# First norm's weight and bias folded into the modulation as short rows on VectorE, and the residual's product moved into the MLP

## The chip, the cores and the metric

The kernel runs on the 8 cores of one Trainium2 chip, each with its own 64 of the 512 latent tokens (and one neighbour on either side). All cores execute the same program and don't talk to each other. The metric is the device time of the slowest core, in microseconds; before the change its median is 1124.23 us.

## The reference, cut to what matters

One layer of a diffusion trunk: a token mixer, a norm, a gated MLP, a second norm, all in fp32. `mod` are six rows of 2048 numbers that depend on `c` alone.

```python
mod = (jax.nn.silu(c) @ w_ada[layer] + b_ada[layer]).reshape(c.shape[0], 1, N_MOD, D_MODEL)
y, yc = token_mixer(modulate(x, mod, 0), ...)
x = layer_norm(ALPHA * x + mod[..., 2, :] * y, ln1_g[layer], ln1_b[layer])
f = conv_ffn(modulate(x, mod, 3), w_up[layer], ffn_conv_w[layer], ffn_conv_b[layer], w_down[layer])
x = layer_norm(ALPHA * x + mod[..., 5, :] * f, ln2_g[layer], ln2_b[layer])

def modulate(x, mod, i):
    return x * (1.0 + mod[..., i + 1, :]) + mod[..., i, :]
```

With `n` the normalized rows (mean 0, variance 1), `g` and `b` the norm's weight and bias, and `s`, `t` rows 4 and 3 of `mod`, what goes into the MLP is `(n*g + b)*(1+s) + t = n * [g*(1+s)] + [b*(1+s) + t]`. Both brackets are rows of 2048 numbers, the same for every token. The residual of the second norm needs the plain `n*g + b`.

## The kernel before, in words

**Stages on every core, in order.** (1) Modulation rows 0 and 1, the keys' and values' projection; (2) the rest of the combined input projection, with the modulation rows 2 to 5 worked out beside it on VectorE; (3) attention (softmax over six tiles of rows) and mLSTM; (4) the sums over tokens and the values; (5) the output projection, 16 units of weights; (6) the join: gate, residual, first norm, turned for the MLP; (7) the MLP's gate and up projections, 88 units, with a convolution on GpSimd per group of 8; (8) the down projection, 44 units; (9) second norm and output.

**The weight stream.** The weights of (5), (7) and (8) come as 148 units of 1 MB each (`stream`), which SyncE loads in order into a ring of 9, later 10 slots (`fetch_stream`, line 539). A slot is refilled when TensorE has ended the unit that was in it (`unit_done`). Units 0 to 15 are the output projection's; 16 (`GATE0`) is the first of the MLP; unit 25 (`JOIN`) may be loaded once the norm's statistics are there. Of a unit ScalarE makes the high part `s_hi` (line 939), up to three units ahead of TensorE, VectorE the low part `ring_lo` (line 1359), and TensorE multiplies both (line 1889): 12 products for a unit of the output or gate projection, 8 for one of the up projection. In the down projection TensorE reads the slots directly (line 1993).

**The rows.** VectorE sums the products of `w_ada` tile by tile (`add_ada`), TensorE adds over the partitions, and `keep_mod_row` (line 1169) adds the bias and keeps a row as [4 x 512] numbers on four partitions, in `mod_row`. Two such buffers serve three rows and one bias in turn. SyncE writes each row to DRAM (`send_row`) and loads the next bias (`fetch_row`), waiting for the row and for its own transfer, in the middle of the projection's weight loads. Before the output projection it reads the rows back, broadcast to the 66 tokens, into `gate1`, `shift2` and `scale2` (line 606); it also loads the norm's bias `shift_r` (line 601) and weight `gain_r` (line 611) in that form.

**GpSimd.** Beside its DMA issues it forms, on [66 x 2048] tiles while the output projection runs, `scale2+1` (line 662), its product with the bias, the sum with `shift2`, and the product with the weight (all through the helper `tt`, line 657), and reports them as `ln1_ready`. When ScalarE has normalized the rows into `nrm` (line 967), GpSimd multiplies them by `gain_r` and adds `shift_r` (line 657) for the second norm's residual; then it waits for the first convolution of the MLP.

**Engines' order.** Each engine executes its instructions strictly in the order written; waits on semaphores stand in that order too. In the softmax VectorE alternates `top` (maximum) and `scale` (reciprocal, scaling) over the tiles with modulation tiles between (`add_ada_late`).

## Time and profile before

| | us |
|---|---|
| median of 3 runs (lowest, highest) | 1124.23 (1123.88, 1127.14) |
| the profiled execution | 1110.29 |
| its span on the slowest core (core 1) | 1108.7 |
| spans of the eight cores | 1096.9 to 1108.7 |

The profiler records one execution; the page below is that of its slowest core. Section 2 cuts the span into 40 slices of 27.7 us. PE is TensorE, DVE VectorE, ACT ScalarE, POOL GpSimd; each digit is the busy share in tenths (9 is 90% or more), PEclk the clock granted to TensorE in tenths of full speed, DMA the share of the core's 16 DMA engines. Slice 23 begins at 610 us, near the start of the output projection; the join lies in slices 25 and 26, the MLP from 26 on, the down projection from 36 on.

```profile
span 1108.7 us, 12605 instructions; the slowest of 8 cores (1096.9 to 1108.7 us)
PE 908.1 (82%) x4292; PEld 561.5 (51%) x4292; DVE 620.3 (56%) x608; ACT 376.6 (34%) x401; POOL 231.6 (21%) x217
PE   3499896877899798899999687889999889876665
DVE  0223245897467762847655876888877777600003
ACT  0223223331211302323233533577777666500000
POOL 0000011022112220211000450434555444410000
PEclk9999899988899899888899887799999998999998
DMA  8999959399699989665188976399999999999993
GB/s 268 336 325 338 347 186 321 108 318 320 228 320 328 349 302 310 195 204 202 58 276 315 287 239 227 137 337 340 343 338 342 332 336 343 342 335 345 344 334 135
```

### The profile page before, as it was taken

How to read it: one execution, taken by the hardware profiler on the slowest of the kernel's cores; microseconds unless marked ns; L12 is line 12 of the kernel's file. 1: busy time of each engine (PE TensorE's matmuls, PEld its weight loads, DVE VectorE, ACT ScalarE, POOL GpSimd, SP SyncE). 2: the span in 40 equal slices, each digit the busy share in tenths (PEclk: the TensorE clock that was granted, in tenths of full speed). 3: DMA queues.
4: the chain of work that ended last, by engine and by line, in shares of the span. 5: the costliest groups of instructions: out<-in, count | busy, mean ns of one | idle time of the engine just before them, and what ended most of it. 6: DMA issues, size and time to landing. Idle time of an engine off the chain costs nothing.

```text
span 1108.7 us, 12605 instructions; the slowest of 8 cores (1096.9 to 1108.7 us)
## 1 busy us (share of the span) xinstructions
PE 908.1 (82%) x4292; PEld 561.5 (51%) x4292; DVE 620.3 (56%) x608; ACT 376.6 (34%) x401; POOL 231.6 (21%) x217
## 2 busy tenths in 40 slices
PE   3499896877899798899999687889999889876665
PEld 0266572554666684466777344455555555521211
DVE  0223245897467762847655876888877777600003
ACT  0223223331211302323233533577777666500000
POOL 0000011022112220211000450434555444410000
PEclk9999899988899899888899887799999998999998
DMA  8999959399699989665188976399999999999993
GB/s 268 336 325 338 347 186 321 108 318 320 228 320 328 349 302 310 195 204 202 58 276 315 287 239 227 137 337 340 343 338 342 332 336 343 342 335 345 344 334 135
DMA packets 60414, 315.72 MB, mean 285 GB/s; under 512 B 7217, under 2 KB 7865, under 8 KB 36015
## 3 DMA queue, kind: packets, MB, share of 16 engines
q1 hardware_dynamic: 41919, 247.79, 65.9%
q0 software_dynamic: 18432, 67.12, 18.1%
q8 instruction: 36, 0.59, 0.2%
q14 instruction: 27, 0.22, 0.1%
HBM read 314.26 MB, written 0.57 MB: 284 GB/s over the span
## 4 chain that ended last, share of the span: by engine, by line
PE 46%; DMA 28%; DVE 13%; issue 5%; ACT 4%; POOL 1%; SPq 0%; DVEq 0%; POOLq 0%; ACTq 0%
PE ps L1889 15%; DMA ring<-stream 12%; DMA wada<-ada 7%; DVE ring_lo L1359 6%; DMA raw<-z_w 4%; DMA dve_w<-ada 3%; PE ps L1508 3%; PE ps L1543 3%; DVE dve_acc L1136 3%; ACT s_hi L939 3%; PE ps L1517 2%; PE ps L1873 2%; PE ps L1506 2%; PE ps L1542 2%; PE ps L1618 1%
## 5 line engine op out<-in xcount | busy, mean ns | idle before, releaser
L1359 DVE TENSOR_TENSOR ring_lo<-ring,s_hi 128x2048 fp32r<-128x2048 f32 (+1 forms) x107 | 258.0, 2439 | 66.8 <-ACT s_hi L939 66.8
L939 ACT ACTIVATE s_hi<-ring 128x2048 fp32r<-128x2048 f32 (+1 forms) x107 | 197.6, 1862 | 92.9 <-PE ps L1889 81.3
L1889 PE MATMUL ps<-s_hi,x_st 128*128 128x512 f32 (+1 forms) x352 | 144.0, 415 | 32.0 <-DVE ring_lo L1359 31.8
L1889 PE MATMUL ps<-ring_lo,x_st 128*64 128x512 f32 (+1 forms) x352 | 138.6, 404 | 0.0
L1136 DVE SCALAR_TENSOR_TENSOR dve_acc<-dve_w,cT_s,dve_acc 128x1024 f32<-128x1024 f32 x90 | 115.3, 1281 | 21.6 <-DMA dve_w<-ada 17.0
L639 POOL DMA_DIRECT2D dve_w<-ada x96 | 51.3, 535 | 352.1 <-DVE dve_acc L1136 197.1
L1993 PE MATMUL ps<-ring,h_all 128*64 128x512 f32 x352 | 85.3, 610 | 36.6 <-DMA ring<-stream 35.4
L1042 DVE TENSOR_TENSOR w_lo<-raw,w_hi 128x1024 fp32r<-128x1024 f32 x22 | 26.9, 1224 | 146.7 <-ACT w_hi L724 146.7
L1889 PEld LDWEIGHTS ps<-s_hi,x_st 128*128 128x128 f32 (+1 forms) x352 | 59.1, 168 | 79.7 <-issue 53.2
L1405 DVE TENSOR_TENSOR down_sb<-ps,gate 128x512 f32<-128x512 f32 x2 | 1.4, 691 | 130.9 <-PE ps L1993 130.9
L1993 PEld LDWEIGHTS ps<-ring,h_all 128*64 128x64 f32 x352 | 25.1, 138 | 94.6 <-issue 94.4
L1517 PE MATMUL ps<-wada,cpad 128*32 128x512 f32 x256 | 42.3, 738 | 37.1 <-DMA wada<-ada 37.1
L1889 PE MATMUL ps<-s_hi,x_lo 128*66 128x512 f32 x176 | 71.2, 405 | 0.0
L724 ACT ACTIVATE w_hi<-raw 128x1024 fp32r<-128x1024 f32 x22 | 23.2, 1055 | 134.1 <-DMA raw<-z_w 134.1
L1889 PEld LDWEIGHTS ps<-ring_lo,x_st 128*64 128x64 f32 (+1 forms) x352 | 49.1, 140 | 25.0 <-issue 1.8
L1561 PE MATMUL ps<-raw,h_own 128*66 128x512 f32 x96 | 47.8, 629 | 10.0 <-DMA raw<-z_w 6.4
L657 POOL TENSOR_TENSOR conv<-gT,vecs 128x256 f32<-128x256 f32 x11 | 24.6, 2240 | 126.4 <-ACT gT L986 126.4
L1542 PE MATMUL ps<-hT_hi,w_hi 128*128 128x256 f32 x112 | 35.4, 316 | 17.9 <-DVE w_lo L1042 17.9
L1543 PE MATMUL ps<-hT_hi,w_hi 128*128 128x512 f32 x112 | 45.9, 409 | 0.0
L1543 PE MATMUL ps<-hT_lo,w_hi 128*128 128x512 f32 x112 | 45.7, 408 | 0.0
L1543 PE MATMUL ps<-hT_hi,w_lo 128*128 128x512 f32 x112 | 45.2, 404 | 0.0
L657 POOL TENSOR_TENSOR nrm<-nrm,gain_r 66x2048 f32<-66x2048 f32 (+1 forms) x2 | 6.5, 3274 | 173.3 <-ACT nrm L1023 127.2
(281 smaller groups left out, 1671.5 us busy)
## 6 DMA issues: line engine op xcount, KB each, us to landing
ring<-stream SPq DMA_DIRECT2D x148, 1024.0 KB, 17.0
dve_w<-ada POOLq DMA_DIRECT2D x96, 512.0 KB, 7.3
wada<-ada SPq DMA_DIRECT2D x32, 1024.0 KB, 13.8
raw<-z_w SPq DMA_DIRECT2D x56, 512.0 KB, 7.6
late_w<-ada POOLq DMA_DIRECT2D x32, 512.0 KB, 5.2
wv<-w_v SPq DMA_DIRECT2D x16, 512.0 KB, 5.2
xT_s<-xT SPq DMA_DIRECT2D x4, 1536.0 KB, 18.5
xnat_s<-xnat SPq DMA_DIRECT2D x16, 384.0 KB, 7.2
```

The source lines that it names most:

```text
L639: pool.dma_start(dve_w[m % ADA_SLOTS][:], io["ada25"][i, k]).then_inc(dve_w_in[m % ADA_SLOTS], 16)
L657: return nc.gpsimd.tensor_tensor(dst, a, b, op)
L939: nc.scalar.activation(s_hi[:, n % HI, cols], ring[SLOT_OF[n]][:, cols], ACT.Copy).then_inc(s_hi_ready, 1)
L1136: nc.vector.scalar_tensor_tensor(acc[:], w[:], cT[:, k:k + 1], acc[:], ALU.mult, ALU.add)\
L1359: nc.vector.tensor_tensor(ring_lo[SLOT_OF[n]][:, cols], ring[SLOT_OF[n]][:, cols], s_hi[:, n % HI, cols].bitcast(F32), ALU.subtract).then_ ...
L1508: mm = nc.tensor.matmul(ps[:, 2 * p + i, :], lhs, hh[:, kt, CTX:TOK], start=first, stop=last)
L1517: mm = nc.tensor.matmul(ps[32 * k:32 * k + 32, 6, :], cpad[:, 4 * s + k, :], wada[:, s, k, :], start=(s == 0), stop=(s == 3))
L1542: nc.tensor.matmul(ps[:, 2 + x, 0:CTX], lhs, hh[:, kt, 0:CTX], start=first, stop=last)
L1543: mm = nc.tensor.matmul(ps[:, x, :], lhs, hh[:, kt, CTX:TOK], start=first, stop=last)
L1561: mm = nc.tensor.matmul(ps[0:NT, bank, :], h_own[:, flat(kt, NT)], raw[:, n % RAWS, e * 512:(e + 1) * 512], start=(kt == 0), stop=(kt == K ...
L1889: mm = nc.tensor.matmul(dst[0:rows, :], lhs, w[:, cols], start=first and p == 0, stop=last and p == len(stationary) - 1)
L1993: mm = nc.tensor.matmul(ps[r * OWN:(r + 1) * OWN, c, :], h_all[:, f, :], ring[SLOT_OF[n]][:, cols], start=(f == 0), stop=(f == FC - 1))
```

## The change

The norm's weight and bias are loaded as short rows, [4 x 512] on four partitions (`gain_rows`, `shift_rows`), and a third small buffer (`bias5`) takes the last row's bias, so that `mod_row[1]` isn't used twice. VectorE combines the rows in four operations (`fold_rows`) once the last of the three is kept, in the softmax ahead of `scale(1)`. SyncE sends the results in the place of the plain rows 1 and 2, both after the projection; the broadcast loads ahead of the output projection bring them as they are needed by the norm. GpSimd's four operations in the output projection and `ln1_ready` are gone. The broadcast `gain_r` and `shift_r` are only needed for the residual, and are loaded behind stream unit 24; the residual's two operations (`keep_x1`) run on GpSimd ahead of the fourth group's convolution.

```diff
@@ SyncE
-                for i in range(2):
-                    if n == min(ada_done_after(2 * i + 1) + 6, NU - 1):
-                        send_row(i)
-                        fetch_row(i + 2)
+                if n == min(ada_done_after(1) + 6, NU - 1):
+                    send_row(0)
+                    fetch_row(2)
...
             sp.dma_start(wm[:], io["w_m"]).then_inc(mem_in, 16)
+            sp.dma_start(bias5[:], io["bias25"][3]).then_inc(row_in, 16)
+            for dst, row in [(gain_rows, 0), (shift_rows, 1)]:
+                sp.dma_start(dst[:], io["ln"][row].rearrange("(a m) -> a m", m=512)).then_inc(ln1_in, 16)
             sp.wait_ge(arow_sent, 16)
...
-            send_row(2)
+            sp.wait_ge(row_ready, IN_STREAM + 1)
+            sp.dma_start(mod_d[1], mod_row[1][:]).then_inc(row_sent, 16)
+            sp.dma_start(mod_d[2], gain_rows[:]).then_inc(row_sent, 16)
             fetch_stream(3)
...
             sp.dma_start(res[:], io["x_own"]).then_inc(rows_in, 16)
-            sp.dma_start(shift_r[:], io["ln"][1].partition_broadcast(NT)).then_inc(rows_in, 16)
...
                     sp.wait_ge(y_lo_ready, 4)
-                    sp.dma_start(gain_r[:], io["ln"][0].partition_broadcast(NT)).then_inc(fold_in, 16)
...
+                if n == JOIN - 1:
+                    sp.wait_ge(row_ready, IN_STREAM + 2)
+                    sp.dma_start(gain_r[:], io["ln"][0].partition_broadcast(NT)).then_inc(ln1_in, 16)
+                    sp.dma_start(shift_r[:], io["ln"][1].partition_broadcast(NT)).then_inc(ln1_in, 16)
@@ GpSimd
-            pool.wait_ge(rows_in, 16 * 5)
-            own_chain.after(nc.gpsimd.tensor_scalar(scale2[:], scale2[:], 1.0, None, ALU.add))
-            own_chain.after(tt(nrm[:], scale2[:], shift_r[:], ALU.mult))
-            tt(shift2[:], shift2[:], nrm[:], ALU.add).then_inc(ln1_ready, 1)
-            pool.wait_ge(fold_in, 80)
-            tt(scale2[:], scale2[:], gain_r[:], ALU.mult).then_inc(ln1_ready, 1)
-
-            pool.wait_ge(n_ready, 1)
-            own_chain.after(tt(nrm[:], nrm[:], gain_r[:], ALU.mult))
-            tt(nrm[:], nrm[:], shift_r[:], ALU.add).then_inc(x1a_ready, 1)
+            def keep_x1():
+                pool.wait_ge(n_ready, 1)
+                pool.wait_ge(ln1_in, 16 * 4)
+                own_chain.after(tt(nrm[:], nrm[:], gain_r[:], ALU.mult))
+                tt(nrm[:], nrm[:], shift_r[:], ALU.add).then_inc(x1a_ready, 1)
...
             for j in range(CT):
+                if j == 3:
+                    keep_x1()
                 pool.wait_ge(gT_kept, j + 1)
@@ VectorE
+            def fold_rows():
+                dve.wait_ge(row_ready, IN_STREAM)
+                dve.wait_ge(ln1_in, 32)
+                scale = mod_row[0]
+                own_chain.after(nc.vector.tensor_scalar(scale[:], scale[:], 1.0, None, ALU.add))
+                own_chain.after(nc.vector.tensor_tensor(shift_rows[:], shift_rows[:], scale[:], ALU.mult))
+                nc.vector.tensor_tensor(gain_rows[:], gain_rows[:], scale[:], ALU.mult)
+                nc.vector.tensor_tensor(mod_row[1][:], mod_row[1][:], shift_rows[:], ALU.add).then_inc(row_ready, 1)
...
             for i in range(len(TILES)):
+                if i == 1:
+                    fold_rows()
                 scale(i)
...
-            dve.wait_ge(ln1_ready, 2)
```

VectorE and TensorE wait for four instead of five loads of rows ahead of the join, TensorE for four of the small tables' loads, and the waits on the count of rows that stand behind `keep_mod_row5` go up by one.

## Rows read from the trace of the kernel before

**Rows 1.** The cores view: span and mean granted clock.
```profile
core 4: 1107.6 us, clock 0.938
```

**Rows 2.** Busy time by stretch: from:to, length, engines, clock, DMA share, GB/s.
```profile
653.00:660.00 7.00, 4.73 (x12) 2.58 (x12) 6.53 (x3) 0.66 (x1) 0.00 (x0) 0.61 0.40 152
...
706.00:713.00 7.00, 5.36 (x12) 2.63 (x12) 7.00 (x2) 0.56 (x1) 5.13 (x1) 0.53 0.20 84
...
720.00:730.00 10.00, 8.49 (x40) 5.28 (x39) 9.62 (x5) 7.92 (x6) 0.00 (x0) 1.00 1.01 333
```

**Rows 3.** Timeline of TensorE in the output projection: start, length, operation, [idle before, releaser].
```profile
618.65 0.66 PE L1889 MATMUL ps<-s_hi,y_hi 128*66 128x512 f32 x1 [1.49 <-DVE ring_lo L1359]
...
623.80 0.40 PE L1889 MATMUL ps<-s_hi,y_hi 128*66 128x512 f32 x1
...
637.63 0.66 PE L1889 MATMUL ps<-s_hi,y_hi 128*66 128x512 f32 x1 [3.73 <-DVE ring_lo L1359]
...
660.43 4.06 PE L1927 MATMUL ps<-res,alpha_id 66*66 66x512 f32 x8
```

**Rows 4.** Timeline of GpSimd, 600 to 730 us.
```profile
624.70 5.67 POOL L662 TENSOR_SCALAR scale<-scale 66x2048 f32<-66x2048 f32 x1 [100.98 <-DMA scale<-mod_d]
630.52 4.71 POOL L657 TENSOR_TENSOR nrm<-scale,shift_r 66x2048 f32<-66x2048 f32 x1
...
646.35 6.63 POOL L657 TENSOR_TENSOR scale<-scale,gain_r 66x2048 f32<-66x2048 f32 x1
699.15 5.44 POOL L657 TENSOR_TENSOR nrm<-nrm,gain_r 66x2048 f32<-66x2048 f32 x1 [46.17 <-ACT nrm L967]
704.73 6.40 POOL L657 TENSOR_TENSOR nrm<-nrm,shift_r 66x2048 f32<-66x2048 f32 x1
```

**Rows 5.** Timeline of VectorE in the same stretch.
```profile
630.71 4.57 DVE L1401 TENSOR_SCALAR alpha_id<-ident 66x66 f32<-66x66 f32 x1
...
697.85 2.28 DVE L1359 TENSOR_TENSOR ring_lo<-ring,s_hi 128x2048 fp32r<-128x2048 f32 x1
700.92 16.77 DVE L1359 TENSOR_TENSOR ring_lo<-ring,s_hi 128x2048 fp32r<-128x2048 f32 x4 [0.79 <-ACT s_hi L939]
```

**Rows 6.** Timeline of VectorE, the up units of the MLP's third group.
```profile
788.64 9.44 DVE L1359 TENSOR_TENSOR ring_lo<-ring,s_hi 128x2048 fp32r<-128x2048 f32 x4 [1.03 <-ACT s_hi L939]
```

**Rows 7.** The chain that ended last: start, length, operation.
```profile
664.48 13.77 PE ps L1889 x60
...
700.39 2.96 PE ps L1889 x12
```

**Rows 8.** Timeline of TensorE of core 4: unit 2's first product, the residual's.
```profile
619.62 0.67 PE L1889 MATMUL ps<-s_hi,y_hi 128*66 128x512 f32 x1 [1.51 <-DVE ring_lo L1359]
...
657.12 3.60 PE L1927 MATMUL ps<-res,alpha_id 66*66 66x512 f32 x8
```

**Rows 9.** Timeline of SyncE's DMA issues: the loads of units 27, 29 and 32.
```profile
703.41 0.33 SPq L557 DMA_DIRECT2D ring<-stream  x1
...
716.57 0.33 SPq L557 DMA_DIRECT2D ring<-stream  x1
...
723.70 0.33 SPq L557 DMA_DIRECT2D ring<-stream  x1
```

**Rows 10.** GpSimd's timeline; then loads issued from 785 us (core 1), 775 (core 2).
```profile
801.62 2.39 POOL L657 TENSOR_TENSOR conv<-gT,vecs 128x256 f32<-128x256 f32 x1 [10.09 <-ACT gT L986]
...
ring<-stream SPq DMA_DIRECT2D x4, 1024.0 KB, 13.3
...
ring<-stream SPq DMA_DIRECT2D x8, 1024.0 KB, 11.0
```

**Rows 11.** Timeline of VectorE in the softmax.
```profile
439.14 0.68 DVE L1169 TENSOR_TENSOR mod_row<-ps,mod_row 4x512 f32<-4x512 f32 x1 [0.73 <-PE ps L1618]
...
449.79 0.96 DVE L1260 TENSOR_REDUCE stat<-ps 106x1 f32<-106x768 f32 x1 [0.91 <-PE ps L1721]
```

**Rows 12.** Timeline of TensorE in the input projection.
```profile
364.18 3.51 PE L1579 MATMUL ps<-zq,raw 128*128 128x96 f32 x16 [4.59 <-ACT qn L787]
```

15 lines of the change are left out of this document (9 added, 6 removed).

## Prediction, with its whole working

> **What bounds the kernel now.** I read the cores view first. The span of 1108.7 us is that of the slowest core, 1, but core 4 takes 1107.6 [rows 1]; a gain must therefore be worked out for more than one core.
>
> Then the busy time in stretches. From 720 us on the DMA engines are busy throughout (1.01, 333 GB/s), while in 706 to 713 us they are busy for 0.20 and in 653 to 660 us for 0.40 of the time [rows 2]; the slices of the page show the same up to the last one. Every stream unit is 1.05 MB and all have to come through. So the end of the kernel is the moment from which the stream flows without a gap, plus bytes over rate: whatever is gained before that moment reaches the end in full, and whatever an engine loses after it costs nothing as long as transfers are still queued. The question is thus what keeps the stream from flowing between 620 and 720 us.
>
> The stream stops because its slots are full, and they are full because TensorE stands. The timeline of TensorE in the output projection shows four gaps, the longest of 3.73 us, ended by VectorE's `ring_lo` (line 1359) [rows 3]. The first product behind it takes 0.66 us, one in the flow 0.40 [rows 3], and the granted clock of 653 to 660 us, behind another gap, is 0.61 [rows 2]: the engine runs near its lower level, 1.2 GHz, behind a long gap, and at 2.4 GHz elsewhere.
>
> VectorE is late because of GpSimd. GpSimd runs its four row operations from 624.70 to 652.98 us [rows 4]. In that time even a 66x66 scaling of the identity takes 4.57 us on VectorE [rows 5]. Undisturbed, a `ring_lo` takes 2.28 us [rows 5]. A tiny operation that lasts about as long as one of GpSimd's (4.71 us for the one that runs then [rows 4]) says that VectorE waits for GpSimd's whole instruction. The same is seen behind the join: GpSimd's two residual products run from 699.15 to 711.13 us [rows 4] and four `ring_lo` take 16.77 us [rows 5] where four in the steady loop take 9.44 [rows 6].
>
> **Removed: the three GpSimd products and the scaling in the output projection.** Sixty products, five units, take 13.77 us without a gap [rows 7]: 2.75 us a unit. The first disturbed stretch reaches from unit 2 to unit 10. Unit 2 runs at the low clock for an earlier reason, 5.15 us from its first product to unit 3's [rows 3], and stays so. Undisturbed, VectorE needs 2.28 us a unit, less than TensorE's 2.75, so the nine units take 5.15 + 8 x 2.75 = 27.2 us. Core 1 took 660.43 - 618.65 = 41.8 us [rows 3], a loss of 14.6. Core 4 took 657.12 - 619.62 = 37.5 us [rows 8], a loss of 10.3. The two differ by how GpSimd's instructions fall between VectorE's. The wait for GpSimd's results before the norm is free today: GpSimd is done at 652.98 and VectorE comes to it at 684.7.
>
> Can the stream feed the faster stage? Unit 15's slot is freed by unit 6, near 635 us. A unit transfers in 1.05 MB / 333 GB/s = 3.15 us; with the four ahead of it unit 15 would be in before 650, and ScalarE first wants it when unit 12 is done, near 655. So all 14.6 (10.3) count. The two broadcast loads that leave this stretch (0.54 MB each, 3.2 us together) only help.
>
> **Moved: the residual's product.** Behind the join the stall disappears. Unit 17 ends at 703.41 us, unit 22 at 723.70 (a slot is refetched as its unit ends) [rows 9]: 20.3 us. Undisturbed they are two gate units of 2.96 us [rows 7] and three up units at VectorE's 9.44/4 = 2.36 us [rows 6]: 13.0 us. The slot of unit 19 is refetched at 716.57 [rows 9] and would be at 703.41 + 2 x 2.96 = 709.3: **7.2 us**, and this is the gain of the stream, as from there it has no gap.
>
> The product now runs before the fourth convolution. GpSimd idles 10.09 us there [rows 10], and the product takes 5.44 + 6.40 = 11.8 us [rows 4]. VectorE and TensorE lose the same 7.2 us there as they lose now; the two engines contend wherever the product is put. What hides it is the queue: at that point a unit lands 13.3 us after its issue on core 1, and 11.0 us on core 2 [rows 10]. A lone unit, issued at 703.41 [rows 9], is in by 707.4 to 708 (0.20 of the 7 us from 706 on is 1.4 us [rows 2]), some 4.5 us after, 1.4 beyond its own transfer. So at least 11.0 - 1.4 = 9.6 us of work are queued against a stop of 7.2 us. I cost it at nothing; with that cover gone it costs 7.2 us. GpSimd's convolution starts about 2 us later, as TensorE's does, at no cost. The LN rows are now loaded behind unit 24, in the join, where the stream waits for the norm anyway: 1.08 MB, 3.2 us, inside a stretch that is idle until unit 16 ends.
>
> The Trainium skill (SBUF — State Buffer, "SBUF: two separate sides") speaks against this part: VectorE and GpSimd share one port pair, whoever starts first holds it for the whole instruction, and the other "fully blocks". By that rule the moved product stalls VectorE exactly as before; the 4.57 us of the 66x66 operation [rows 5] agree. Taken alone it would make the move worth nothing and leave the time at the first rival's; that the stream's queue covers it is this trace's part.
>
> **Added: four short operations on VectorE in the softmax.** A [4 x 512] add out of PSUM takes 0.68 us [rows 11]. One scalar operation and three products come to at most 4 x 0.68 = 2.7 us, and below that to nothing where VectorE idles; the same 512 columns put them near the upper end: 2.5. They stand ahead of the second scaling, near 448 us. VectorE idles 0.91 us ahead of 449.79 [rows 11] and is full behind it, and the probabilities lead the way to the next stage, so 2.5 - 0.9 = **1.6 us** are lost (0 to 2.7). Behind the waiting engine stand the next maximum and the late modulation tiles. The two small loads it waits for are issued near 410 us, 38 us before their use.
>
> **Changed: SyncE's queue.** One of three row round trips inside the projection goes: SyncE waits for the row, and then for its transfer, before it fetches on. ScalarE gets `raw` late and TensorE stands 4.59 us behind it [rows 12]. But that stretch moves its bytes at 0.9 to 1.0 of the DMA engines and waits for the modulation tiles too, so I take **0.5 us** gain (0 to 4.6). The two rows' send now waits for the folded rows, some 13 us later than now; behind it on SyncE stands stream unit 3, which has to wait for the first head's products until 481 us in any case. Three loads of 8 KB ahead of `arow` cost nothing.
>
> **Sum.** Core 1: 14.6 + 7.2 - 1.6 + 0.5 = 20.7, so 1088.0 us. Core 4: 10.3 + 7.2 - 1.1 = 16.4, from 1107.6: 1091.2 us. Core 4 is the slowest then, and the span falls from 1108.7 to 1091.2, by **17.5 us**. The profiled execution takes 1110.3 us with what lies around its span; the median of the runs is 1124.2. The difference, 14 us, is one between executions and none of the change's, so 1124.2 - 17.5 = **1106.7 us**.
>
> **The rivals.**
> First, the queue doesn't cover the moved product, as the stream is not yet behind when it starts earlier. For it: the cover is 9.6 us against 7.2 on core 2, a thin margin. Against: 13.3 on core 1. Then 7.2 comes back: 1113.9 us.
> Second, the out stage's gain turns into a wait for the stream. For it: seven units pass while their slots are freed one by one. Against: in 653 to 660 us the DMA engines idle for more than half the time [rows 2], and no gap of TensorE in this stage is ended by a transfer. What is left is 7.2 - 1.1 = 6.1: 1118.1 us.
> Third, the change doesn't do what it says: VectorE's slow operations come from something that stays (the transfers into SBUF), and only the 1.6 us of short operations shows: 1125.8 us, no change that can be told. Against: 16.77 us for four operations with the DMA at 0.20.
> Fourth, the other side: VectorE blocks in the softmax for its two small loads, as SyncE issues them behind the last projection unit and the queue is served in order. Each us past 448 is one of the end's. It decides from 17.5 us late, at 465 us. Should the rows only land with stream unit 3 (issued 481), 33 us are lost and the time is 1140 us. Against: they are issued in front of `arow`, which is there in time now.
>
> **How the numbers follow.** My forecast has 0.70, with an own range of 1099 (the hindered cores' 20.7 and the 4.6 of the projection) to 1113; the first rival 0.12, the second 0.09, the third 0.06, the fourth 0.03. The range of 1098 to 1115 takes in the forecast and the first rival, 0.82. About 0.3% (3.4 us) is what can be told from no change: faster 0.91, same 0.06, slower 0.03.
>
> **What would show it.** In the profile after: no GpSimd operation between 600 us and the first convolution; each `ring_lo` of the output projection near 2.28 us; no gap of TensorE over 1.5 us from unit 3 to unit 15, which takes 27 us up to the residual's product; the stream without a gap from unit 16's end on; two slow GpSimd operations ahead of the fourth convolution, VectorE and TensorE stopped there by some 7 us while DMA stays at 0.99; four short VectorE operations of 2 to 2.7 us in the softmax. A DMA share under 0.9 at the fourth convolution would be the first rival, gaps of TensorE ended by ScalarE's wait for `ring` the second. The prediction is wrong if the stretch before the softmax, which I leave all but unchanged, moves.

## The result, and the profile after

| | before | after |
|---|---|---|
| median, lowest to highest, of 4 runs each (us) | 1124.06, 1119.88 to 1127.14 | 1106.11, 1097.46 to 1122.53 |
| the profiled execution (us) | 1110.29 | 1107.65 |
| its span, slowest core (us) | 1108.7 (core 1) | 1106.1 (core 2) |

The ratio of the times is 0.9845, with a 95% interval of 0.9807 to 0.9884: 17.4 us faster (13.0 to 21.7), where 17.5 was forecast. The slowest run after, 1122.53 us, in which four cores have a granted clock of 0.88 and the others 0.94, is not in the ratio. The two profiled executions differ by 2.6 us only. The one of before was far below its median, and the one of after spent 5.0 and 4.0 us more than before's in the two stretches ahead of the softmax (table below). In two further profiles of the same kernel the first of these stretches is 0.9 and 1.0 us longer than before's, the second 0.2 and 2.3. So whole spans say little here, and what follows goes stage by stage.

From the page of the changed kernel, slowest core (the eight spans are 1083.9 to 1106.1 us), 40 slices of 27.7 us:

```profile
POOL 0000011022112220021000000035855544410000
...
DMA  8999969399799999677359899699999999999993
GB/s 271 327 330 330 334 213 313 97 299 311 232 289 303 307 286 294 222 223 232 115 168 295 258 321 321 224 335 346 339 332 341 323 334 345 336 337 344 339 339 115
```

GpSimd's 4 and 5 in slices 23 and 24 of before and its 4 in slice 26 are zeros, and slice 29 has an 8 for its 5: the moved product. The DMA digits of slices 24 to 26 are 9, 9, 6 where before has 7, 6, 3, with 321, 321 and 224 GB/s against 239, 227 and 137. The stage in which the stream used to stop moves near the rate of the MLP.

The output projection on TensorE (timeline of core 2: start, length, operation, [idle before, releaser]); the first row is unit 2's first product, the second the residual's:

```profile
633.95 0.66 PE L1907 MATMUL ps<-s_hi,y_hi 128*66 128x512 f32 x1 [1.51 <-DVE ring_lo L1378]
...
661.48 3.60 PE L1945 MATMUL ps<-res,alpha_id 66*66 66x512 f32 x8
```

661.48 - 633.95 = 27.5 us, against 41.8 on the slowest core of before [rows 3] and 37.5 on core 4 [rows 8]. In the same stretch (windows: from:to, length, engines, clock, DMA share, GB/s):

```profile
637.00:661.00 24.00, 24.00 (x100) 14.04 (x99) 19.63 (x13) 15.57 (x9) 0.00 (x0) 0.95 0.93 322
...
706.00:713.00 7.00, 7.00 (x31) 4.28 (x29) 5.54 (x3) 5.38 (x4) 0.00 (x0) 1.00 0.92 316
```

From 637 us on TensorE is busy for 24.00 of 24 us: behind unit 2 no product waits for VectorE, nor for a transfer. The granted clock is 0.95 to 1.00 where [rows 2] have 0.61 and 0.53, and the DMA share 0.93 and 0.92 where they have 0.40 and 0.20. On VectorE:

```profile
643.63 0.19 DVE L1420 TENSOR_SCALAR alpha_id<-ident 66x66 f32<-66x66 f32 x1
644.31 2.29 DVE L1378 TENSOR_TENSOR ring_lo<-ring,s_hi 128x2048 fp32r<-128x2048 f32 x1 [0.49 <-ACT s_hi L946]
...
700.63 2.29 DVE L1378 TENSOR_TENSOR ring_lo<-ring,s_hi 128x2048 fp32r<-128x2048 f32 x1 [0.78 <-ACT s_hi L946]
```

The 66x66 scaling takes 0.19 us where it took 4.57 [rows 5], and behind the join VectorE waits for ScalarE between its operations, where four of them took 16.77 us in one block [rows 5]. SyncE issues the loads of units 27 and 32 (timeline of its queue; the start of a group of two is the earlier load's):

```profile
703.96 3.10 SPq L559 DMA_DIRECT2D ring<-stream  x2
...
716.65 2.54 SPq L559 DMA_DIRECT2D ring<-stream  x2
```

Unit 27's load leaves at 703.96, unit 32's at 716.65: 12.7 us, where 13.0 were forecast and [rows 9] have 20.3. So far the trace reads as forecast. What it doesn't show as forecast is the softmax (VectorE's timeline):

```profile
461.96 0.41 DVE L1189 TENSOR_SCALAR mod_row<-mod_row 4x512 f32<-4x512 f32 x1
...
465.26 0.95 DVE L1277 TENSOR_REDUCE stat<-ps 106x1 f32<-106x768 f32 x1
...
472.43 0.96 DVE L1277 TENSOR_REDUCE stat<-ps 104x1 f32<-104x768 f32 x1 [2.47 <-PE ps L1739]
```

The four new operations run from 461.96 to 464.47, where the second tile's reciprocal begins: 2.51 us, the price assumed, and nothing stands ahead of them for the two small loads: the fourth rival is out. The next maximum (465.26) waits for nothing, so the idle 0.91 us of [rows 11] is used up as forecast. But ahead of the last maximum VectorE now idles 2.47 us for TensorE's scores. TensorE in that stretch tells why; first before (core 1), then after:

```profile
449.61 0.76 PE L1731 MATMUL ps<-ident,prob 106*128 106x106 f32 x6
450.21 1.88 PE L1720 MATMUL ps<-zkv,qt 128*104 128x512 f32 x4
```

```profile
465.60 1.29 PE L1749 MATMUL ps<-ident,prob 106*128 106x106 f32 x6 [1.95 <-DVE prob L1285]
466.69 2.96 PE L1738 MATMUL ps<-zkv,qt 128*104 128x512 f32 x4
```

Before, TensorE goes through this stretch without a gap. After, it waits 1.95 us for the second tile's probabilities, whose scaling stands behind the four operations, and the transposition and the scores behind the gap are slower, 1.29 for 0.76 and 2.96 for 1.88 us. Together 1.95 + 0.53 + 1.08 = 3.6 us; counted from the second tile's maximum (444.69 before, 458.66 after), the last one (454.88 and 472.43) comes 3.6 us later.

The wait is the same on every core, the slowness behind it is not. In the three profiles of the changed kernel TensorE waits 1.94 or 1.95 us there on all 24 cores. On 9 of them the four products behind take 1.88 us, as before, and the softmax stage of the table below is 2.0 us longer (17.2 for 15.3); on 15 they take 2.8 to 3.5 us, and the stage is 3.6 us longer on 13 and 5.0 on two. Core 1 of the first profile is one of the 9. The window around its four products, which start at 457.64 us, and the one around those of core 2:

```profile
457.00:461.00 4.00, 3.93 (x14) 1.79 (x15) 3.66 (x6) 1.65 (x4) 0.53 (x1) 1.00 0.23 90
```

```profile
466.00:470.00 4.00, 4.00 (x11) 1.82 (x10) 3.63 (x6) 1.64 (x4) 0.81 (x2) 0.64 0.23 59
```

The granted clock is 1.00 on the one and 0.64 on the other, which is 1.2 GHz for most of the window, behind the same wait. In the same 4 us it is 1.00 on all 9 and 0.57 to 0.70 on the 15. Why it falls on some cores only stays open.

The product in its new place (GpSimd, core 2; its second operation, at 791.18, takes 6.42 us):

```profile
784.42 6.61 POOL L666 TENSOR_TENSOR nrm<-nrm,gain_r 66x2048 f32<-66x2048 f32 x1
```

VectorE in the second profile of the same kernel, core 0, where the six `ring_lo` beside the product stand in one row:

```profile
766.28 23.01 DVE L1378 TENSOR_TENSOR ring_lo<-ring,s_hi 128x2048 fp32r<-128x2048 f32 x6 [1.03 <-ACT s_hi L946]
```

Windows of that core:

```profile
770.00:780.00 10.00, 4.75 (x17) 2.59 (x16) 10.00 (x3) 4.40 (x4) 9.86 (x2) 0.89 0.99 347
```

And its stream loads issued from 755 to 770 us, then those from 775 to 795 (count, KB, us from issue to landing):

```profile
ring<-stream SPq DMA_DIRECT2D x5, 1024.0 KB, 12.9
...
ring<-stream SPq DMA_DIRECT2D x4, 1024.0 KB, 6.6
```

The product's two operations take 13.0 us beside VectorE's, and six `ring_lo` take 23.0, where six of the steady loop's 2.36 us [rows 6] take 14.2: VectorE loses 8.8 us, not 7.2. Two of the six carry it, one for each of GpSimd's operations:

```profile
771.23 6.66 DVE L1378 TENSOR_TENSOR ring_lo<-ring,s_hi 128x2048 fp32r<-128x2048 f32 x1
```

The one behind it, at 777.81, takes 6.65 us; the other four take 2.28 to 2.83. Behind the join of the kernel before there are two as well, of 5.82 and 6.62 us, in the block of four of [rows 5]. TensorE is busy for less than half of 770 to 780 us while the DMA engines stay at 0.99. The landing time falls from 12.9 to 6.6 us: the queue pays for the stop, and some 2 us of it are left over a lone unit's 4.5. The stream sees the stop as late loads. The last one ahead of it and the second behind it, and the time that the last one ahead takes to land:

```profile
773.62 0.33 SPq L559 DMA_DIRECT2D ring<-stream  x1
...
787.64 0.33 SPq L559 DMA_DIRECT2D ring<-stream  x1
```

```profile
ring<-stream SPq DMA_DIRECT2D x1, 1024.0 KB, 14.4
```

Two loads leave in 14.0 us, 7.7 more than two transfers of 3.15 us take, and 14.4 - 4.5 = 9.9 us are queued ahead. On all 24 cores of the three profiles the stop is 7.7 us by this measure, and the last load ahead of it lands after 12.3 to 15.5 us, which leaves 7.8 to 11.0.

All stages, as a mean over the eight cores, each between the starts of two marking operations, one profiled execution per kernel (the kernels are told below):

```
stage (us)                    before move quarter fold  after again  no-   double j=1   late-  third  round- late, late,
                                     only rows    only               prod. prod.        fold          trip   j=5   spread
start to first row kept       243.9  244.1  246.2 244.9 248.9 244.8 244.5  246.0  247.2 245.0  244.9  245.2  244.9 244.3
from there to first scores    184.7  183.7  187.9 186.3 188.7 184.9 186.1  186.5  187.3 186.6  187.0  190.4  186.1 186.1
last row kept to last scores   15.3   15.3   15.3  18.0  18.1  18.4  18.6   18.1   18.3  15.3   18.7   18.5   15.2  15.3
hid to residual's product      41.1   39.7   29.9  28.5  28.3  28.5  28.2   30.2   30.0  29.8   28.4   28.4   28.0  28.5
to the norm                    35.9   36.1   37.0  35.5  35.7  35.6  35.7   36.6   36.5  36.3   35.4   35.8   35.6  35.6
norm to the first up unit      29.7   21.9   29.9  30.6  22.0  21.9  21.9   22.2   22.3  22.3   22.0   21.9   21.8  22.0
to the last join              369.1  370.8  370.7 369.1 373.1 371.4 370.9  384.5  379.1 372.8  371.4  371.8  370.5  370.6
```

The second row ends with the first scores of the softmax; the 9.4 us from there to the last row kept, the same in all, are left out. In the fourth row `hid` is the last transposition of the hidden rows, just ahead of unit 2. The first up unit is marked by ScalarE's first `usb`, the last join by TensorE's last `down_sb` product, 12.1 or 12.2 us ahead of the end in all. Also left out are the stretches between the softmax and the output projection, 161.6 us before and 159.1 to 162.9 in the others. The changed kernel's three profiles (after, again, third) against before: +2.8 to +3.4 in the softmax (forecast +1.1 to +1.6), -12.6 to -12.8 in the output projection (forecast -14.6 and -10.3 for two cores), -7.7 or -7.8 behind the join (-7.2), and +2.3 (+4.0 in the first) to the last join (0).

### The profile page after: what moved, and what is told of

It is laid out like the page before. It is cut to its first block, busy times and chain, and to the rows that moved or that the text cites. A ratio compares the mean times of both kernels' runs of the same rounds, so it can differ in the third digit from the quotient of the medians.

```text
span 1106.1 us, 12605 instructions; the slowest of 8 cores (1083.9 to 1106.1 us)
## 1 busy us (share of the span) xinstructions
PE 910.1 (82%) x4292; PEld 569.5 (51%) x4292; DVE 610.7 (55%) x612; ACT 377.1 (34%) x401; POOL 208.4 (19%) x213
## 4 chain that ended last, share of the span: by engine, by line
PE 48%; DMA 27%; DVE 11%; issue 5%; ACT 4%; POOL 2%; SPq 1%; DVEq 0%; POOLq 0%; ACTq 0%
PE ps L1907 15%; DMA ring<-stream 12%; DMA wada<-ada 7%; DMA raw<-z_w 5%; DVE ring_lo L1378 4%; PE ps L1561 4%; PE ps L1526 3%; PE ps L1535 2%; ACT s_hi L946 2%; PE ps L1891 2%; DVE dve_acc L1143 2%; PE ps L1524 2%; PE ps L1560 2%; PE ps L1579 2%; DMA dve_w<-ada 2%
## 5 line engine op out<-in xcount | busy, mean ns | idle before, releaser
L1378 DVE TENSOR_TENSOR ring_lo<-ring,s_hi 128x2048 fp32r<-128x2048 f32 (+1 forms) x107 | 251.1, 2372 | 60.3 <-ACT s_hi L946 60.2
L1143 DVE SCALAR_TENSOR_TENSOR dve_acc<-dve_w,cT_s,dve_acc 128x1024 f32<-128x1024 f32 x90 | 115.2, 1280 | 28.5 <-DMA dve_w<-ada 23.9
L1535 PE MATMUL ps<-wada,cpad 128*32 128x512 f32 x256 | 41.8, 731 | 38.7 <-DMA wada<-ada 38.7
L1560 PE MATMUL ps<-hT_hi,w_hi 128*128 128x256 f32 x112 | 37.6, 335 | 16.4 <-DVE w_lo L1049 16.4
L1561 PE MATMUL ps<-hT_hi,w_hi 128*128 128x512 f32 x112 | 49.2, 440 | 0.0
L1561 PE MATMUL ps<-hT_lo,w_hi 128*128 128x512 f32 x112 | 49.2, 439 | 0.0
L1561 PE MATMUL ps<-hT_hi,w_lo 128*128 128x512 f32 x112 | 49.0, 437 | 0.0
L1143 DVE SCALAR_TENSOR_TENSOR dve_acc<-late_w,cT_s,dve_acc 128x1024 f32<-128x1024 f32 x30 | 38.4, 1281 | 7.3 <-DMA late_w<-ada 5.6
```

Of the source, the lines that this page charges most:

```text
L1143: nc.vector.scalar_tensor_tensor(acc[:], w[:], cT[:, k:k + 1], acc[:], ALU.mult, ALU.add)\
L1378: nc.vector.tensor_tensor(ring_lo[SLOT_OF[n]][:, cols], ring[SLOT_OF[n]][:, cols], s_hi[:, n % HI, cols].bitcast(F32), ALU.subtract).then_ ...
L1535: mm = nc.tensor.matmul(ps[32 * k:32 * k + 32, 6, :], cpad[:, 4 * s + k, :], wada[:, s, k, :], start=(s == 0), stop=(s == 3))
L1560: nc.tensor.matmul(ps[:, 2 + x, 0:CTX], lhs, hh[:, kt, 0:CTX], start=first, stop=last)
L1561: mm = nc.tensor.matmul(ps[:, x, :], lhs, hh[:, kt, CTX:TOK], start=first, stop=last)
```

## The experiments

Each comparison is with the kernel before on the same chip, in the same rounds. The runs came in three groups: the record names chip 14 for the first and the second (from the doubled product to the late fold, and the quarter rows) and chip 3 for the third. In the second the granted clocks were lower, 0.89 to 0.92 for most cores, with the kernel before too (0.91 on the mean against 0.92 and 0.93 in the others), so stages are compared with care across groups. The profile of the kernel before belongs to none of them.

**The changed kernel again,** for its stages in another execution and as the mark for the others.

> The changed kernel once more, unaltered, as the yardstick on this chip and for the scatter between executions. My theory: 1.5% faster than before (17 to 18 us). Within the trace, TensorE's stretch from unit 2 to the residual's product takes 27 us on every core (before: 36 to 42), and unit 17's end to unit 22's takes 13 us (before: 20). Rival (the first profile of the changed kernel showed its output projection begin some 10 us later than before): if the later begin belongs to the change, it is there again, 8 us or more after the scores of the softmax's first tile or ahead of them; if it is scatter, it is not.

1098.39 us against 1118.29, ratio 0.9822 (0.9785 to 0.9859). The stages repeat, but for the first two and 1.7 us to the last join, so most of the extra time ahead of the softmax in the first profile belonged to that execution.

**The move alone:** the kernel before, with the residual's product ahead of the fourth convolution.

```diff
-            pool.wait_ge(n_ready, 1)
-            own_chain.after(tt(nrm[:], nrm[:], gain_r[:], ALU.mult))
-            tt(nrm[:], nrm[:], shift_r[:], ALU.add).then_inc(x1a_ready, 1)
...
             for j in range(CT):
+                if j == 3:
+                    pool.wait_ge(n_ready, 1)
+                    own_chain.after(tt(nrm[:], nrm[:], gain_r[:], ALU.mult))
+                    tt(nrm[:], nrm[:], shift_r[:], ALU.add).then_inc(x1a_ready, 1)
```

> The kernel before with one part of the change alone: the residual's two GpSimd operations stand ahead of the fourth convolution. The four GpSimd operations of the output projection stay. My theory: the stall behind the join (7.2 us) goes and is covered by the stream's queue in its new place: 7 us faster than before (ratio 0.9935). Rival, the queue doesn't cover it: no change. Second rival, VectorE's slow operations don't come from GpSimd: no change, and no stall of TensorE at the fourth convolution.

0.9946 (0.9914 to 0.9978), 6.0 us where 7 were expected. The stage behind the join falls from 29.7 to 21.9 us, the stretch to the last join grows by 1.7, and the others move by at most 1.4.

**The fold alone:** the changed kernel with the product ahead of the first convolution, where before it stood in effect.

```diff
-                if j == 3:
+                if j == 0:
                     keep_x1()
```

> The changed kernel with the residual's two GpSimd operations back behind the join (ahead of the first convolution). My theory: the output projection takes 27 us up to the residual's product, the stall behind the join is back: 10 us faster than before (ratio 0.991), 7 us slower than the changed kernel. Rival, the stretch behind the join has slack of its own: as fast as the changed kernel.

0.9899 (0.9866 to 0.9932). The output projection takes 28.5 us, the stage behind the join 30.6 (0.9 more than before), the softmax 18.0, and the stretch to the last join 369.1, as before. VectorE's timeline behind the join (core 6) shows the block of [rows 5] again:

```profile
693.93 16.80 DVE L1378 TENSOR_TENSOR ring_lo<-ring,s_hi 128x2048 fp32r<-128x2048 f32 x4 [0.78 <-ACT s_hi L946]
```

Of 1118.29 us the ratios make 6.0 us for the move and 11.3 for the fold, 17.3 together, against 19.9 for both (interval 15.8 to 24.0): the two parts add up. Together with the stages this puts each saving where the prediction had it: the third rival is out.

**Shorter row operations:** the kernel before, GpSimd's four operations on 512 of 2048 columns, the others stay uncombined. As many instructions, in the same place.

```diff
+            q = slice(0, 512)
-            own_chain.after(nc.gpsimd.tensor_scalar(scale2[:], scale2[:], 1.0, None, ALU.add))
+            own_chain.after(nc.gpsimd.tensor_scalar(scale2[:, q], scale2[:, q], 1.0, None, ALU.add))
...
-            tt(scale2[:], scale2[:], gain_r[:], ALU.mult).then_inc(ln1_ready, 1)
+            tt(scale2[:, q], scale2[:, q], gain_r[:, q], ALU.mult).then_inc(ln1_ready, 1)
```

> The kernel before with its four GpSimd operations of the output projection on the first 512 of the 2048 columns only (the other columns of the norm's rows stay uncombined). Same number of operations, same waits, a quarter of the length. My theory (VectorE waits for a whole GpSimd instruction, so their length counts): TensorE's stretch from unit 2 to the residual's product falls from 41 us to 29 to 31 on the mean of the cores, and 9 to 11 us are gained. Rival, their number counts or the row transfers slow VectorE: 38 to 41 us, no gain.

0.9931 (0.9903 to 0.9958), 7.7 us (4.7 to 10.9) where 9 to 11 were expected, and the output projection takes 29.9 us: 11.2 of the 12.8 us that leaving the operations out gives (41.1 to 28.3). In its own group the three kernels without any of the operations take 29.8 to 30.2 us, so next to nothing is left of their cost. GpSimd, and then VectorE, core 1:

```profile
641.09 2.26 POOL L657 TENSOR_TENSOR nrm<-scale,shift_r 66x512 f32<-66x512 f32 x1
```

```profile
642.13 1.27 DVE L1402 TENSOR_SCALAR alpha_id<-ident 66x66 f32<-66x66 f32 x1
```

The 66x66 scaling ends at 643.40 and the GpSimd operation beside it at 643.35. In [rows 4, 5] the ends are 635.28 and 635.23. The small operation lasts until GpSimd's whole instruction is over, whatever its length, and takes 0.19 us where there is none. VectorE's loss thus grows with GpSimd's elements, and is not a fee per instruction. The Trainium skill (SBUF — State Buffer, "SBUF: two separate sides") says that whichever of the two engines starts first holds the shared port pair for its instruction; these ends agree.

**The product taken out:** one column instead of 2 x 2048.

```diff
-                own_chain.after(tt(nrm[:], nrm[:], gain_r[:], ALU.mult))
-                tt(nrm[:], nrm[:], shift_r[:], ALU.add).then_inc(x1a_ready, 1)
+                tt(nrm[:, 0:1], nrm[:, 0:1], shift_r[:, 0:1], ALU.add).then_inc(x1a_ready, 1)
```

> The changed kernel without the residual's product: the two [66 x 2048] GpSimd operations ahead of the fourth convolution are replaced by one on a single column, so the residual of the second norm lacks weight and bias. It shows what the product costs in its new place. My theory: nothing, the time is the changed kernel's within 2 us, though TensorE's stop of some 7 us at the fourth convolution is gone. Rival (the queue doesn't cover it): up to 7 us faster than the changed kernel.

0.9847 (0.9809 to 0.9885), beside 0.9822 with the product: nothing is gained by leaving it out, though the intervals of the times would still allow some 3 us. From the first up unit to the last join it takes 370.9 us, against 371.4 with it. Its loads issued from 775 to 795 us (core 2):

```profile
ring<-stream SPq DMA_DIRECT2D x7, 1024.0 KB, 14.8
```

They land after 14.8 us, with the product after 6.6 (core 0, above): the 8 us are in the queue and not in the time. The first rival is out. The same run shows that of the +2 us to the last join in the table, 1.8 us are there without the product too (370.9 against 369.1). In the kernels without the product behind the join, TensorE comes to the first up unit 7.8 us earlier, while the bytes of the stream gain 7.2 to 7.6 (20.3 - 12.7), so a part of what the join gives may be paid back to the stream. The fold alone, which leaves the join as it was, has 369.1 as before, so the 1.8 us come with the move; the rest of them isn't explained by these runs.

**How thin is the cover?** The stop doubled, with two idle products in front:

```diff
+                own_chain.after(tt(shift2[:], nrm[:], gain_r[:], ALU.mult))
+                own_chain.after(tt(shift2[:], nrm[:], shift_r[:], ALU.add))
                 own_chain.after(tt(nrm[:], nrm[:], gain_r[:], ALU.mult))
```

> The changed kernel with the residual's product doubled at the fourth convolution: two further [66 x 2048] GpSimd operations on the same inputs write a tile that nobody reads. My theory, the stop is hidden by what is queued on the stream there: without the product a unit lands 14.4 us after its issue, some 13 us of work; one product stops TensorE for 7.5 us and costs 0.5 to 1.5, two stop it for 15 and cost 3 to 5 us more than one: from the end of unit 22 to the last join 375 to 377 us (changed kernel 371.4 to 373.1, without product 371.0). Rival A, the stream hides any stop, as it has its own rate: no more than 1 us above one product. Rival B, nothing is hidden: 7 us more than one product.

0.9962 (0.9944 to 0.998) at 1116.18 us: most of the change's gain is gone. To the last join it takes 384.5 us, 13.1 more than with one product in the first group and 11.7 more than with one in the same group (372.8, late fold, below), where 3 to 5 us were expected. VectorE, core 0:

```profile
778.44 36.59 DVE L1380 TENSOR_TENSOR ring_lo<-ring,s_hi 128x2048 fp32r<-128x2048 f32 x8 [1.19 <-ACT s_hi L948]
```

Windows of that core:

```profile
800.00:810.00 10.00, 5.03 (x19) 2.63 (x18) 10.00 (x3) 3.92 (x3) 9.86 (x3) 0.83 0.39 120
810.00:820.00 10.00, 8.94 (x31) 5.46 (x32) 7.43 (x3) 2.61 (x3) 9.41 (x6) 0.83 0.66 232
```

Its last load ahead of the stop, issued at 786.05 us:

```profile
ring<-stream SPq DMA_DIRECT2D x1, 1024.0 KB, 13.2
```

Eight `ring_lo` take 36.6 us, 17.7 more than 8 x 2.36. The queue holds 13.2 - 4.5 = 8.7 us of work on this core, so some 9 us should be lost here. The DMA engines are at 0.39 and 0.66 once the queue is used up, which is (0.61 + 0.34) x 10 = 9.5 us of transfer time lost. The stretch to the last join shows 11.7 us as a mean; the 2 us beyond stay open. A cost of 3 to 5 us would have taken a queue of 13 to 15 us, so a doubled stop is far past the edge and not just past it.

**The product earlier,** ahead of the second convolution:

```diff
-                if j == 3:
+                if j == 1:
                     keep_x1()
```

> The changed kernel with the product ahead of the second convolution instead of the fourth, 46 us earlier, where a unit lands some 8 to 10 us after its issue and less is queued. My theory: the stop of 7.5 us uses the queue up, and 1 to 2 us more are lost than at the fourth (in front of the first convolution it was 7 to 8 us more). Rival: the place doesn't matter once the stream flows; same time as the changed kernel.

0.9921 (0.9894 to 0.9949), 379.1 us to the last join: 6.3 us more than with the product ahead of the fourth in the same group (372.8, late fold), where 1 to 2 were expected. VectorE, core 7:

```profile
739.38 16.97 DVE L1378 TENSOR_TENSOR ring_lo<-ring,s_hi 128x2048 fp32r<-128x2048 f32 x4 [1.24 <-ACT s_hi L946]
```

Windows of that core:

```profile
740.00:750.00 10.00, 4.14 (x10) 2.06 (x8) 10.00 (x2) 3.48 (x4) 9.65 (x2) 0.66 0.98 363
750.00:760.00 10.00, 7.80 (x32) 4.86 (x33) 7.50 (x4) 3.98 (x3) 0.78 (x1) 0.83 0.41 146
```

Its last load ahead of the stop and the second behind it, and how long the first of them takes to land:

```profile
740.46 0.33 SPq L559 DMA_DIRECT2D ring<-stream  x1
...
756.81 0.33 SPq L559 DMA_DIRECT2D ring<-stream  x1
```

```profile
ring<-stream SPq DMA_DIRECT2D x1, 1024.0 KB, 10.6
```

So 6 us are queued. VectorE loses 7.5 us in four operations, but two loads take 16.35 us to leave, 10.0 more than their transfers: for the stream the stop is longer here than at the fourth convolution. On the eight cores it is 9.7 to 11.0 us against 7.7, and the load ahead of it lands after 9.2 to 11.4 us against 12.3 to 15.5. TensorE is at 0.66 and 0.83 of its clock in these windows, so it frees the slots more slowly; whether that is all of the difference isn't shown. The transfers then fall to 0.41 for one window, 5.9 us lost. The first rival's mechanism is real, and 6.3 us is near its price of 7.2; in the place of the change it doesn't happen. Stop less queue would make some 4 us, as a mean over the cores, so the rule gets the direction and not the size.

**The fold behind the softmax:** the four short operations after the last late modulation tiles.

```diff
             for i in range(len(TILES)):
-                if i == 1:
-                    fold_rows()
...
                 add_ada_late(m)
+            fold_rows()
```

> The changed kernel with the four short VectorE operations behind the softmax, where VectorE waits for the mLSTM's first head (5.7 to 8.6 us of idle time), rather than ahead of the second tile's scaling. My theory: the softmax is as short as before (15.3 us from the last row to the last scores, 18.1 to 18.5 in the changed kernel) and 2.5 to 3 us are gained on the changed kernel. Rival, the later send of the rows holds up SyncE's loads of stream unit 3 and of the values' weights, and the gain is given back there.

0.9855 (0.9819 to 0.989); no run of the changed kernel stands beside it in this group, so its 2.5 to 3 us are shown by the stages alone. The softmax takes 15.3 us on every core, as in the kernel before, 3 less than in the changed one, and the stretches behind it nothing more. VectorE, core 5; the last scores again come after 0.38 us, and the short operations, from 489.96 to 492.54 us, now stand ahead of a wait of 4.76 us for TensorE:

```profile
461.75 0.96 DVE L1277 TENSOR_REDUCE stat<-ps 104x1 f32<-104x768 f32 x1 [0.38 <-PE ps L1738]
...
497.30 0.95 DVE L1321 SCALAR_TENSOR_TENSOR expo<-ps,expo 66x768 f32<-66x768 f32 x1 [4.76 <-PE ps L1828]
```

So the cost of the four operations is that of their place: all of it in the softmax, nothing some 28 us later. The moved product is only just covered here: on this core the DMA engines are at 0.76 from 790 to 800 us, which is 2.4 us of transfers lost.

**The row's round trip put back:** SyncE waits for the fourth row and sends it, inside the projection's loads.

```diff
+                if n == min(ada_done_after(3) + 6, NU - 1):
+                    sp.wait_ge(row_ready, 4)
+                    sp.dma_start(mod_d[1], mod_row[1][:]).then_inc(trip, 16)
+                    sp.wait_ge(trip, 16)
```

> The changed kernel with the second row round trip put back into SyncE's queue inside the projection (wait for row 3, write it to DRAM, wait for the transfer, then fetch on; the row is overwritten later). It undoes the one part of the change that takes waits from SyncE. My theory as predicted: 0.5 us slower than the changed kernel in the input projection. Rival (TensorE's gap there stayed at 4.2 us on the mean without the round trip, 4.6 with it): nothing is lost, as the modulation tiles bound the stretch; the projection takes the same time within 1 us, or less.

0.9868 (0.984 to 0.9896), beside 0.9834 (0.9802 to 0.9866) for the changed kernel on the same chip. SyncE's queue, core 3, has the round trip again between two weight loads:

```profile
354.13 0.27 SPq L543 DMA_DIRECT2D mod_d<-mod_row  x1
362.29 20.61 SPq L490 DMA_DIRECT2D raw<-z_w  x5
```

The load ahead of it left at 350.7 us, the next leaves at 362.29, 11.6 us later. But the changed kernel stops there as well. The same two loads in its queue, core 6:

```profile
355.64 0.51 SPq L489 DMA_DIRECT2D raw<-z_w  x1
...
367.18 0.33 SPq L489 DMA_DIRECT2D raw<-z_w  x1
```

Here 11.5 us lie between them with no round trip, because SyncE waits for TensorE to free the buffer. Its waits from 352 to 368 us have this one (total, times, longest):

```profile
SPq L457 <- PE ps L1597: 11.0, 1, 11.0
```

As a mean over the cores the two loads are 11.9 us apart before, 11.6 with the round trip and 10.4 in the changed kernel on this chip, and the load behind them comes 18.7 us after the first in both of the last two. So the round trip lies inside a stop that is there anyway, and moves one load by 1.2 to 1.5 us.

TensorE's gap behind ScalarE's `qn`, which I had read as its price [rows 12], is there with and without it, as a mean over the cores 4.6 us before, 4.6 in the changed kernel's run on this chip and 3.8 with the round trip.

That gap is not the round trip's. The stretch to the first scores takes 190.4 us with it and 187.0 without, but the intervals of the times overlap, and this stretch scatters by 4 us between executions of one kernel (184.9 to 188.7). The ratios differ by 0.0034, 3.8 us, and whether any of that is real stays open.

**The changed kernel once more,** on chip 3, as the mark of this group.

> The changed kernel once more, as the yardstick for the three beside it. From its two earlier profiles: input projection 185 to 189 us (first kept row to first scores; kernels with the old row round trip 183.7, 184.7 and 187.9), softmax 18.1 to 18.4, output projection 28.4, end of unit 22 to the last join 371.4 to 373.1.

1097.94 us, 0.9834 (0.9802 to 0.9866).

**Two candidates,** late fold with the product ahead of the sixth convolution, and late fold with the product in four quarters, ahead of the third to the sixth.

```diff
-                if j == 3:
+                if j == 5:
                     keep_x1()
```

> The short VectorE operations behind the softmax, and the residual's product ahead of the sixth convolution instead of the fourth. My theory: the stream is further behind there (a unit lands 17 us and more after its issue where the product didn't stop anything before), so TensorE's stop of 9 us is covered with room: end of unit 22 to the last join 371 us, as without the product, and with the shorter softmax 3 to 5 us faster than the changed kernel beside it. Rival: the cost of the product isn't set by the queue; no gain from the later place.

```diff
-            def keep_x1():
+            def keep_x1(q):
...
+                cols = slice(q * 512, (q + 1) * 512)
+                own_chain.after(tt(nrm[:, cols], nrm[:, cols], gain_r[:, cols], ALU.mult))
+                last = tt(nrm[:, cols], nrm[:, cols], shift_r[:, cols], ALU.add)
...
-                if j == 3:
-                    keep_x1()
+                if 2 <= j < 6:
+                    keep_x1(j - 2)
```

> The same with the product in four pieces of 512 columns, one ahead of each of the third to sixth convolutions. My theory: a GpSimd operation of a quarter's length holds VectorE for a quarter of the time, 1.2 to 1.6 us instead of 4.4 to 6.6, and TensorE has no gap over 2 us from it; end of unit 22 to the last join 370 to 371 us, 3 to 5 us faster than the changed kernel. Rival: each of the eight operations costs a full VectorE operation's wait, and the sum is the same.

The first runs in 1094.40 us, 0.9822 (0.9795 to 0.9848), the second in 1097.31, 0.9839 (0.9813 to 0.9865), beside 1097.94, 0.9834 for the changed kernel. By their stages both save the 3 us of the softmax and 0.8 to 0.9 us to the last join; by their times they can't be told from the changed kernel, and the 3 to 5 us that were expected aren't shown. At the sixth convolution the queue is longest: loads issued from 800 to 815 us (core 4) land after 15.5 us, and the DMA share stays full through the stop (0.99 from 815 to 825 us, 1.02 from 825 to 835).

In quarters, GpSimd's operations take 3.35 and 3.15 us (core 2). No product of TensorE waits over 1.5 us there, and the one behind a wait of 1.32 us takes 0.41 us, as in the flow.

## Why the prediction was right, and where it missed

**The total:** 17.4 us measured (0.9807 to 0.9884), 17.5 forecast. In the first and third group 19.9 and 18.5 us. The two gains are where the forecast had them, but that the sum meets the measured time within 0.1 us is luck: the interval is 13.0 to 21.7, and by the stages of the second profile the terms are 12.6 + 7.8 - 3.1 - 2.3 = 15.0, where the forecast had 10.3 + 7.2 - 1.6 + 0.5 = 16.4 for the core that it took as the slowest (16.4 from 1107.6 is 17.5 from 1108.7). Too small a gain in the output projection and two costs taken too small or at nothing offset each other.

**The output projection.** Forecast 14.6 us on core 1, 10.3 on core 4; measured 12.6 to 12.8 as a mean over the cores, 27.5 us from unit 2 to the residual's product against 27.2 forecast. Each `ring_lo` takes 2.29 us, and TensorE's gaps beyond unit 2 are gone. The cause, VectorE waiting for GpSimd's whole instruction, is shown by the quarter-length operations. The step "core 4 is the slowest then" isn't borne out: the slowest core changes from one execution to the next (2, 4 and 6 in the three profiles of the changed kernel), and in the first of them core 4 is one of the shorter (1088.3 us). The mean over the cores is a better base than two cores of one execution.

**Can the stream feed it?** Yes: no gap of TensorE behind unit 2 is ended by a transfer or by ScalarE there, and the loads run at 0.93. The second rival is out.

**Behind the join.** Forecast 7.2 us; 7.7 to 7.8 measured, with both parts and with the move alone, and none with the fold alone (0.9 us longer).

**The moved product costs next to nothing in its new place:** measured 0.5 us (371.4 against 370.9), within what two executions differ by. The step "lose the same 7.2 us" was a little small: VectorE loses 8.8 us and the stream sees a stop of 7.7. Two of VectorE's operations are held in either place, but here both wait 4.4 us, where behind the join the first waited 3.5, as VectorE stood for ScalarE for 0.8 us before it; two more are lengthened by 0.4 and 0.6 us beside GpSimd's operations of the convolutions. The cover of 9.6 us was worked out wrongly. It takes 1.4 us off the landing time of 11.0, but a lone load lands after 4.5 to 4.7, its own transfer included, and that transfer is due without any stop. So 11.0 - 4.5 = 6.5 us were covered on core 2, less than the 7.2 to be hidden, and by this row 0.7 us should have been lost there. It held because the median of a window understates the queue at the stop: the last load ahead of it lands after 12.3 to 15.5 us, a cover of 7.8 to 11.0 on all 24 cores. So the mechanism was right, and the margin partly luck. It is as thin as 0.1 us on one core, lost 2.4 us of transfers on one core of the late fold, and was gone where the product stood earlier (6.3 us) or was doubled (12 to 13 us).

**Four short operations in the softmax.** The failed step is that VectorE's idle 0.91 us ahead of 449.79 may be taken off, "so 2.5 - 0.9 = 1.6 us are lost". The duration was right (2.51 us), the subtraction wrong, and the bound of 2.7 was exceeded: 2.8 to 3.4 us measured. The engine that sets this stretch is TensorE, which had no gap there; VectorE's idle time was its wait for TensorE, and of the scaling that comes 2.5 us later TensorE had only 0.6 to spare (2.51 - 1.95). That makes 2.0 us on the cores whose clock stays, within the forecast's bound. On 15 of 24 cores the granted clock falls behind the gap and 1.6 us or more come on top, which no term had. The late fold gives the 3 us of the stage back.

**SyncE's queue.** The forecast of 0.5 us is neither shown nor refuted; its upper bound, 4.6, rested on a gap [rows 12] that the round trip doesn't make. The step "SyncE waits for the row, and then for its transfer, before it fetches on" is so, but the next load would wait for its buffer nearly as long (10.4 against 11.9 us).

**The stretch before the softmax,** which I had said must not move, took 9 us more in the profiled execution after. Most of that was the execution's and not the change's: in both others it differs from before by 1.1 and 3.3 us in sum. But in no profile of the changed kernel is it shorter than before. The ten profiles without the second round trip have 184.9 to 188.7 us from the first row to the first scores, 186.6 on the mean, where the kernel before has 184.7, the move alone 183.7 and the quarter rows 187.9. No gain is seen there, and a loss of a us or two isn't excluded.

**To the last join:** +2 us that no step had, of which 1.8 are there without the product. The mean span of the eight cores falls by 15.5 us in the second profile and 13.8 in the third (there with +2.3 of the stretch ahead of the softmax), below the 17.4 to 19.9 us of the times. The profile of before is one execution, 14 us under the median shown, and where its advantage lies isn't seen in these rows; that stays open.

## What to carry to other kernels

While GpSimd works on wide SBUF tiles, VectorE stands for the whole of each instruction, so shrink such work (here to rows of [4 x 512] before the broadcast) or put it where transfers are queued, and compare the stop with the landing time less a lone load's, at the last load ahead of it and on every core, before you trust it. Before you put a price on a wait in a queue, see whether the next entry would have waited for something else. Before you subtract an engine's idle time from what you add to it, look at the engine it idles for: if that one has no gap and needs the result behind your addition, it is delayed, and its clock may fall behind the wait. And take terms from the mean over the cores of a stage and not from the slowest core of one execution.

## What was not expected of the hardware

What a stop costs isn't in proportion to its length: doubling VectorE's loss from 8.8 to 17.7 us took its cost from 0.5 to 12 or 13 us. The same wait of 1.95 us is followed by a granted clock of 1.00 on 9 of 24 cores and of 0.57 to 0.70 on the other 15. A GpSimd product of [66 x 2048] takes 4.7 us where VectorE's operation beside it is tiny [rows 4], and 6.4 to 6.6 where `ring_lo` of 2.28 us alternate with it; one of [66 x 512] takes 3.15 to 3.35 there. The alternation stretches both engines: VectorE's operation at 771.23 us waits for GpSimd's of 769.12 to 775.73, and GpSimd's next, begun at 775.88, ends 4.4 us behind that one of VectorE's (777.89 to 782.31). The wait runs in both directions.
